# Rows of the normed inputs on multiples of 16 bytes, and tiles of 455 tokens in place of 456

### Which function is being tuned?

```python
for l in range(DEPTH):
    h = rms_norm(x, norm1_g[l])
    z = h @ w_in[l]                                   # 1024 -> 3584
    lru_x, lru_gate, sc_b, sc_c, sc_x = split(z)      # 1024, 1024, 512, 512, 512
    lru_x = causal_dwconv(lru_x, lru_conv_w[l]) + lru_conv_b[l]      # 4 taps
    y_lru = rg_lru(lru_x, ...) * gelu(lru_gate)       # block-diagonal gates, h = a*h + b
    y_sc = sc_b * causal_dwconv(sc_c * sc_x, sc_conv_w[l])           # 3 taps
    x = x + concatenate([y_lru, y_sc]) @ w_out[l]     # 1536 -> 1024
    h = rms_norm(x, norm2_g[l])
    u = causal_dwconv(h @ w_up[l], ffn_conv_w[l])     # 1024 -> 6144, 3 taps
    gate, up = split(u)
    x = x + (gelu(gate) * up) @ w_down[l]             # 3072 -> 1024
return rms_norm(x, final_g)
```

### Which lines change?

The rows of HA and HB become PITCH = 464 elements (928 bytes) long in place of 459 (918 bytes). HB holds two halo columns in place of three and is read from column 0; its tokens start at column 2. HA keeps its three halo columns. The tiles are cut evenly: eight of 455 tokens and the last of 456, in place of eight of 456 and the last of 448.

```diff
+FHALO = 2
 WMAX = 456
+PITCH = 464
+def tile_widths(S, W):
+    n = (S + W - 1) // W
+    return [(S * (t + 1)) // n - (S * t) // n for t in range(n)]
...
-    widths = [min(W, S - s0) for s0 in range(0, S, W)]
+    widths = tile_widths(S, W)
...
-        HA0 = sb("HA", [128, KD, W + HALO], BF16)
-        HB = [sb("HB%d" % i, [128, KD, W + HALO], BF16) for i in range(2)]
+        HA0 = sb("HA", [128, KD, PITCH], BF16)
+        HB = [sb("HB%d" % i, [128, KD, PITCH], BF16) for i in range(2)]
...
-                        project_as_it_comes(wt, HB[u % 2], b, 1, w + 2, s_dve_h2, count("nm2", u, 0)).then_inc(s_pe_u, 1)
+                        project_as_it_comes(wt, HB[u % 2], b, 0, w + FHALO, s_dve_h2, count("nm2", u, 0)).then_inc(s_pe_u, 1)
...
-                        project(wt, HB[u % 2], b, 1, w + 2).then_inc(s_pe_u, 1)
+                        project(wt, HB[u % 2], b, 0, w + FHALO).then_inc(s_pe_u, 1)
...
-                    project(piece(u, P_UP + i), HB[u % 2], b, 1, w + 2).then_inc(s_pe_g, 1)
+                    project(piece(u, P_UP + i), HB[u % 2], b, 0, w + FHALO).then_inc(s_pe_g, 1)
...
-                        dst, gcol, done = HB[u % 2][:, i, HALO:HALO + w], l * NVL + V_G2 + i, s_dve_h2
+                        dst, gcol, done = HB[u % 2][:, i, FHALO:FHALO + w], l * NVL + V_G2 + i, s_dve_h2
...
-                        g.tensor_copy(out=HB[u % 2][:, :, 0:HALO], in_=HCAR[:, 1]).then_inc(s_pool_halob, 1)
+                        g.tensor_copy(out=HB[u % 2][:, :, 0:FHALO], in_=HCAR[:, 1, :, 0:FHALO]).then_inc(s_pool_halob, 1)
...
-                    ins = g.tensor_copy(out=HCAR[:, 1], in_=HB[u % 2][:, :, w:w + HALO])
+                    ins = g.tensor_copy(out=HCAR[:, 1, :, 0:FHALO], in_=HB[u % 2][:, :, w:w + FHALO])
```

More of the change, by code:

```diff
@@ L1139, in pool_program @@
                     if tile(u) == 0:
-                        g.memset(HB[u % 2][:, :, 0:HALO], 0.0).then_inc(s_pool_halob, 1)
+                        g.memset(HB[u % 2][:, :, 0:FHALO], 0.0).then_inc(s_pool_halob, 1)
                     else:
-                        g.tensor_copy(out=HB[u % 2][:, :, 0:HALO], in_=HCAR[:, 1]).then_inc(s_pool_halob, 1)
+                        g.tensor_copy(out=HB[u % 2][:, :, 0:FHALO], in_=HCAR[:, 1, :, 0:FHALO]).then_inc(s_pool_halob, 1)
                 elif kind == "carb":
                     g.wait_ge(s_pool_halob, count("halob", u, 0))
-                    ins = g.tensor_copy(out=HCAR[:, 1], in_=HB[u % 2][:, :, w:w + HALO])
+                    ins = g.tensor_copy(out=HCAR[:, 1, :, 0:FHALO], in_=HB[u % 2][:, :, w:w + FHALO])
                     ins._wait_ge(s_dve_h2, count("nm2", u, 7))
@@ L1242, in run @@
     in_maps = []
+    widths = tile_widths(S, W)
+    starts = [sum(widths[:t]) for t in range(NT)]
     for b in range(ncores):
-        xp = np.zeros((NT * W, D), np.float32)
-        xp[0:S] = x[b]
+        xp = np.zeros((NT, W, D), np.float32)
+        for t in range(NT):
+            xp[t, 0:widths[t]] = x[b, starts[t]:starts[t] + widths[t]]
         m = dict(wts)
@@ L1251, in run @@
     for b in range(ncores):
-        o = np.asarray(res.results[b]["out_t"], dtype=np.float32).reshape(NT, 128, KD, W)
-        out[b] = o.transpose(0, 3, 2, 1).reshape(NT * W, D)[0:S]
+        o = np.asarray(res.results[b]["out_t"], dtype=np.float32).reshape(NT, 128, KD, W).transpose(0, 3, 2, 1).reshape(NT, W, D)
+        for t in range(NT):
+            out[b, starts[t]:starts[t] + widths[t]] = o[t, 0:widths[t]]
     return out
```

### Where does the old version spend its time?

The page is one execution under the profiler, slowest core; times in us unless marked ns, Lnnn a source line. Parts: engine busy times, 40 slices in busy tenths (PEclk is TensorE's granted clock), DMA queues, the critical chain, the costliest instruction groups (busy, mean ns, idle before and its releaser), DMA issues.

```text
span 3443.7 us, 51740 instructions; the slowest of 8 cores (3432.7 to 3443.7 us)
## 1 busy us (share of the span) xinstructions
PE 3264.8 (95%) x16518; PEld 1609.5 (47%) x16518; DVE 2592.5 (75%) x4002; ACT 1856.2 (54%) x3121; POOL 1213.1 (35%) x1280
## 2 busy tenths in 40 slices
PE   6999998999999999999999999999999999999998
PEld 2444543444444444444444444444444444444444
DVE  6686776777787777777778787777868777877776
ACT  6656446463645646463736364554646473645543
POOL 1545423333342524242322333342433243332332
PEclk8999999999999999999999999999999999999999
DMA  8677768686868777775656556555555564555554
GB/s 185 131 163 165 163 171 229 201 228 172 239 162 234 201 203 208 200 221 167 206 165 204 158 153 203 164 192 165 192 165 189 166 198 155 165 161 172 169 188 139
DMA packets 301064, 629.81 MB, mean 183 GB/s; under 512 B 34816, under 2 KB 34944, under 8 KB 294784
## 3 DMA queue, kind: packets, MB, share of 16 engines
q1 hardware_dynamic: 280800, 566.73, 52.7%
q0 software_dynamic: 20000, 59.78, 11.3%
HBM read 623.17 MB, written 92.34 MB: 208 GB/s over the span
## 4 chain that ended last, share of the span: by engine, by line
PE 54%; DVE 16%; ACT 12%; issue 9%; POOL 5%; DMA 4%; SPq 0%; ACTq 0%; POOLq 0%; DVEq 0%
PE PS L653 31%; PE PS L764 15%; PE PS L736 7%; DVE T L985 4%; DVE GU L1063 2%; DVE GU L1074 2%; DVE HS L1032 2%; POOL ACTB L1171 1%; POOL SQF L1114 1%; ACT GU L905 1%; ACT M L865 1%; ACT GU L897 1%; DMA X<-x_t 1%; ACT A L851 1%; DVE HB L976 1%
## 5 line engine op out<-in xcount | busy, mean ns | idle before, releaser
L653 PE MATMUL PS<-HB,WR 128*128 128x458 bf16 (+2 forms) x6984 | 1454.1, 358 | 29.4 <-DVE Y L1043 25.0
L1171 POOL TENSOR_TENSOR ACTB<-GU 128x456 bf16<-128x456 f32 (+1 forms) x432 | 523.5, 1216 | 1520.7 <-ACT GU L911 1520.5
L653 PEld LDWEIGHTS PS<-HB,WR 128*128 128x128 bf16 x6984 | 681.7, 98 | 719.2 <-DVE Y L1043 31.7
L1063 DVE SCALAR_TENSOR_TENSOR GU<-PS,V,GU 128x456 f32<-128x456 f32 (+1 forms) x864 | 596.1, 690 | 286.7 <-ACT GU L897 266.2
L764 PE MATMUL PS<-ACTB,WR 128*128 128x456 bf16 (+1 forms) x3456 | 719.2, 359 | 76.3 <-POOL ACTB L1171 39.2
L653 PE MATMUL PS<-HA,WR 128*128 128x459 bf16 (+3 forms) x3672 | 769.9, 359 | 16.9 <-ACT RS L814 8.7
L1074 DVE SCALAR_TENSOR_TENSOR GU<-PS,V,GU 128x456 f32<-128x456 f32 (+1 forms) x864 | 595.7, 690 | 107.9 <-ACT GU L905 75.0
L653 PEld LDWEIGHTS PS<-HA,WR 128*128 128x128 bf16 x3672 | 358.7, 98 | 381.6 <-issue 13.6
L764 PEld LDWEIGHTS PS<-ACTB,WR 128*128 128x128 bf16 x3456 | 335.5, 98 | 427.5 <-issue 60.2
L905 ACT ACTIVATE GU<-PS,V 128x456 f32<-128x456 f32 (+1 forms) x432 | 275.7, 638 | 392.7 <-PE PS L653 392.4
L911 ACT ACTIVATE GU<-GU 128x456 f32<-128x456 f32 (+1 forms) x432 | 248.1, 581 | 394.1 <-DVE GU L1074 392.9
(11 more groups left out here) (100 smaller groups left out, 2225.9 us busy)
## 6 DMA issues: line engine op xcount, KB each, us to landing
WR<-w_b SPq DMA_DIRECT2D x1792, 256.0 KB, 3.5
WR<-w_f POOLq DMA_DIRECT2D x112, 256.0 KB, 5.4
w_b<-WR SPq DMA_DIRECT2D x112, 256.0 KB, 4.7
w_b<-w_f POOLq DMA_DIRECT2D x112, 256.0 KB, 5.3
x_m<-X SPq DMA_DIRECT2D x9, 1824.0 KB, 9.2
X<-x_m SPq DMA_DIRECT2D x9, 1824.0 KB, 10.6
out_t<-X SPq DMA_DIRECT2D x8, 1824.0 KB, 6.7
X<-x_t SPq DMA_DIRECT2D x7, 1824.0 KB, 15.4
```

The lines of the kernel that those rows point to most:

```text
L653: ins = pe.matmul(PS[b][:, 0:cn], lhsT=wt[:, k * 128:(k + 1) * 128], rhs=src[:, k, c0:c0 + cn], start=(k == 0), stop=(k == KD - 1))
L1063: ins = v.scalar_tensor_tensor(out=U(f)[:, 0:w], in0=PS[bank[("u", u, i)]][:, tap:tap + w], scalar=vcol(l, V_FCW + tap * N_UP + N_FF + i), ...
L1171: ins = g.tensor_tensor(out=ACTB[:, f % NACT, 0:w], in0=G(f)[:, 0:w], in1=U(f)[:, 0:w], op=ALU.mult)
```

### What were the times without the change?

| | |
|---|---|
| median of 3 runs | 3473.2 us (3449.8 to 3850.86) |
| the profiled execution's own time | 3444.7 us |
| its span on the slowest core | 3443.7 us |
| spans of the 8 cores | 3432.7 to 3443.7 us |
| granted TensorE clock, by core | 0.985 to 0.987 |
| TensorE matmul, busy | 3264.8 us, 95%, 16,518 matmuls |
| VectorE / ScalarE / GpSimd, busy | 75% / 54% / 35% |
| chain of waits by engine | PE 54%, DVE 16%, ACT 12%, issue 9% |

### What happened to the run time?

About level: a run takes 0.37% less time than it did.

| | before | after |
|---|---|---|
| median of 20 runs | 3469.47 us | 3444.81 us |
| profiled execution, its own time | 3444.7 us | 3445.01 us |
| median span of a single core, over many runs | 3444.9 us (176 spans) | 3435.6 us (144 spans) |
| mean granted clock of those spans | 0.9853 | 0.9845 |

The ratio after to before is 0.9963, 95% interval 0.9947 to 0.998: a gain of 0.37%, which is 12.8 us of 3469 (7 to 18). Some executions show a lower granted clock on the cores of one die or both and take longer; they are in the medians of all runs and left out of the ratio and of the two last rows, so the difference of the medians (24.7 us) overstates the change. The single profile of before is one of the quickest executions of that kernel, so the two profiled times say nothing of the gain. It has to be read in the matmuls.

A forecast was written before the change was run, and what follows sets the result against it. TensorE was taken to bound the kernel. Aligned rows could save 15.9 + 7.2 = 23 us, of which 14 us were taken; from a median of 3473.2 us, judged rather high, it forecast 3452 us, range 3420 to 3478.

The forecast's parts named there:

- TensorE's stream bounds: TensorE busy 95% of the span, matmuls almost without gap; only the distance between matmul starts can move the end.
- the address of the read is in its pitch: Excess over column time is 4.8 ns for HB, 5.0 for HA, 2.5 for ACTB, whose rows lie on multiples of 16.
- The forecast's 23: 2.3 ns off 6,912 FFN up and gate matmuls, 2.5 off 2,880 reading HA from column 0: 15.9 + 7.2 = 23 us.
- Only half to two thirds of it would come: Part of the excess may belong to things other than the address, so 14 us of the 23 were taken.
- One column less in 16 of the 18 units: 16 units lose one column a matmul, each layer's last tile gains eight; claimed to cancel, no columns removed.
- All of the pitch gain lies on the path: The whole 14 us gain was claimed to lie on TensorE's chain.
- The mixer's gate matmuls gain nothing: They still start at column 3 of HA, six bytes off, so no gain was expected.
- An odd column count might cost 5 ns: Strongest opposing case: odd counts on some 13,000 matmuls cost 65 us, about 3530 us; slower by over 2% given 0.03.
- a start on a multiple of 16 bytes: Aligned rows might bring HB and HA down to ACTB's excess of 2.5 ns, saving 2.3 and 2.5 ns a matmul.

### Why was the prediction right in size, and where its steps missed?

The prediction read TensorE as the bound, forecast 14 us less and 3452 us, within 2%; measured were 12.8 us less (7 to 18) and 3444.81 us. The main cause of the gain is the row distance of HA and HB, 928 bytes in place of 918: with the rows alone changed and the old tiles kept, the kernel took 0.9946 (0.9927 to 0.9966) of the time before, with the tiles alone 1.001 (0.9992 to 1.0029). That 14 us were forecast and 12.8 measured is in good part luck: the steps that missed went opposite ways.

The pitch is the distance from one matmul's start to the next one's at full granted clock. HB is the FFN's normed input, HA the mixer's; ACTB and Y, read by the FFN's down and the mixer's output projection, lay on multiples of 16 bytes all along.

- The forecast said that TensorE's stream bounds, and that the address of the read is in its pitch: right. It took 195.6, 196.3 and 192.5 ns for HB, HA and ACTB and hoped for 2.3 and 2.5 ns of the difference. HB went from 195.7 to 193.4 and HA from 196.6 to 193.4; on 6,144 and 2,560 matmuls that is 14.3 + 8.2 = 22.5 us. The forecast's 23 counted the last tiles in; on their 450 columns the old rows cost HB only 0.5 ns (190.5 against 190.0 on the new rows).
- Only half to two thirds of it would come, as part of the excess might have another origin: this step failed, and the right number came by a wrong reason. The excess came back nearly whole. What took part of the gain away was elsewhere, in the next two points.
- One column less in 16 of the 18 units (a layer's pass over one tile) and eight more in the two last tiles cancel: this step failed. A column less gave nothing where the rows already lay well (456 columns 192.5 ns, 455 columns 192.6), while the last tiles' eight more cost 3.4 ns a matmul there. On rows at multiples of 16 bytes the pitch goes by pairs of columns: 455 and 456 take 192.6, 457 and 458 take 193.4. The rows alone cut TensorE's stream by 21.5 us, the rows with the new tiles by 17.2, and a core's median span was 3431.2 against 3435.6 us. The even tiles cost about 4 us.
- All of the pitch gain lies on the path: only in part. The stream got 17.2 us shorter and a core's median span 9.3 us (3444.9 to 3435.6); with the rows alone it was 21.5 and 13.7 us, so about 8 us were given back both times. The mean granted clock of these spans fell from 0.9853 to 0.9845, which is 0.0008 of 3440, an estimate of some 3 us. TensorE's idle time, mean of the cores of the profiled run, was 160 us before and 167 after, and 4.6 us of the 7 are waits for weights from DRAM (4.0 and 8.6 us). On the slowest core of after they are this line of the waits (us in total, times, longest):

```profile
PE PS L661 <- DMA WR<-w_b: 13.5, 5, 5.0
```

  On the slowest core before it was this:

```profile
PE PS L653 <- DMA WR<-w_b: 6.4, 3, 3.2
```

  But this idle time differs from run to run: with only the tiles changed, which is no faster, it was 165 us, 9.3 of them waits for weights, and with three other row distances 160. So the lower clock is shown and its 3 us are estimated; of the other 5 us that were given back the cause stays open, idle time or chance.
- The mixer's gate matmuls gain nothing: nearly so, 194.4 to 193.5 ns, 0.9 us in all.
- An odd column count might cost 5 ns on some 13,000 matmuls, 65 us in all: it does not; 455 columns take what 456 take, 192.6 ns. (The matmuls with an odd count are 12,444, which makes it 62 us.)
- The reading of the mechanism, a start on a multiple of 16 bytes, was too narrow. With every row of HB read from 8 bytes off at the new distance of 928 bytes, the pitch stayed at 193.4 ns and the time at 0.9964 (0.9941 to 0.9988). With 920 bytes between rows, the rows 8 bytes off took 196 ns and their neighbours at 0 took 192.5. Y's rows, put 918 bytes apart, went from 192.6 to 193.7 ns. What the change bought is that all rows of a tile stand at the same offset from a multiple of 16 bytes. Which offset still counts: with HA's rows 944 bytes apart and all 14 bytes off, 458 columns took 195.9 ns in every row nearly alike, no better than the old layout; 2 bytes off cost HB 0.8 ns, 4 and 8 bytes nothing.

The Trainium skill, "SBUF — State Buffer", section "Specifications (TRN2)", puts the lines of this memory at 16 bytes, each new one at a penalty. The traces agree in part: 457 or 458 columns that touch 58 lines run at 193.4 ns, whether they start on a line or 8 bytes into it, and those that touch 59 at 195.9, though these also start 14 bytes off. But 455 columns that touch 58 lines, 4 bytes off, take 192.7, and the cost of a changing offset comes on top. The Trainium skill, "TensorE: Matmul & The Clock Gate", section "Back-to-back issue gap", gives the start-to-start gap of an isolated matmul at full clock as columns / 2.4 + 2.5 ns, and says that this counts too much at large column counts in a real stream with weight loads. The formula fits this stream at 456 columns (192.5 ns) and is 0.5 ns short at 455 and 459, so here it does not count too much.

What stays open is the rule behind the old rows' cost. On HB a row that lies further behind a multiple of 16 bytes than the row read before it takes 196.0 to 197.5 ns and one that lies nearer 192.4 to 193.8, in 15 of the 16 row means at 918 bytes (457 and 458 columns) and in all at 920 and 924. Two of HA's eight rows at 459 columns and three of Y's twelve do not follow it, and at 450 columns the old rows cost 0.5 ns on average. It was read from means by row after the runs, and no run varied the order of the rows.

### What carries over to other kernels?

When a stream of matmuls bounds, read the distance of their starts, not their lengths, and compare tensors with the same number of columns: 2 to 3 ns of 195 on half the matmuls made 0.5% of the time here. Make the row distance of a moving operand a multiple of 16 bytes, even where a halo makes the row odd; a common shift of all rows by 4 or 8 bytes is harmless here, one by 2 bytes costs 0.8 ns and one by 14 bytes 2.5. Check both parts of a double change apart: here the rows gave the gain and the even tiles took about a fifth of it back.

### What was not expected of the hardware?

- The pitch at full granted clock goes in pairs of columns: 189.2 ns at 448, 190.0 at 450, 192.6 at 455 and 456, 193.4 at 457 and 458, 194.3 at 459.
- The same row, at the same offset of 8 bytes and with the same 457 columns, takes 193 or 196 ns: 193 where the row read before it was also 8 bytes off, 196 where it was at 0.
- The mean granted clock differs slightly between the kernels: 0.9853 before, 0.9845 after, 0.9841 with the rows alone. A shorter TensorE stream is not the whole of it, as it was 0.9848 with the tiles alone, whose stream is 1.0 us longer. The cause was not tested.
